# FFN2 gate and up weights as the stationary operand, two products a tile

## What was changed

For the gate and up chunks of the second FFN, the weights become stationary in tiles of 128x128, and the high and low parts of the 66 rows lie side by side in `u2_both` and move together, 132 columns. Each tile has two matmuls, of `w_hi` and of `w_lo`; the second adds low x low as well. The results come out with features on partitions, in two halves that VectorE sums with a reduction. The transposes of the hidden values go; 1/rms lies along the columns now, so it is spread over the partitions by one matmul with a diagonal matrix and applied by two multiplications a block. Each block's gate and up results take two banks each in place of one. The down chunks are computed as before.

```diff
-    u2_hi = after("u2_hi", [P, KD, M], F32R)
-    u2_lo = after("u2_lo", [P, KD, M], F32R)
+    u2_both = after("u2_both", [P, KD, 2, M], F32R)
+    u2_hi, u2_lo = u2_both[:, :, 0, :], u2_both[:, :, 1, :]
...
 ScalarE
             def silu2_of(b):
-                result, n = f"Ug{b}", up_width(b)
-                wait_full(act, result)
-                act.wait_ge(inverse2, 1)
-                if b >= 2:
-
-                    wait_read(act, f"Uu{b - 2}")
-                act.activation(silu2[:, b % 2, 0:n], bank_of(result)[0:M, 0:n], ACT.Silu,
-                               scale=stat[0:M, 28:29]).then_inc(read_of(result), 1)
-
-            def turned_hidden(b):
+                x = sg2[:, b % 2, 0:up_width(b) // P, :]
+                act.wait_ge(gate2_made, b + 1)
+                act.activation(x, x, ACT.Silu).then_inc(silu2_made, 1)
+
+            def top_hidden(b):
                 n = up_width(b) // P
-                wait_full(act, f"hh{b}")
-                act.activation(hid_hi2[:, 4 * b:4 * b + n, :], tiles(f"hh{b}", n, M), ACT.Copy).then_inc(hid2_top, 1)
+                act.wait_ge(hid2_made, b + 1)
+                act.activation(hid_hi2[:, 4 * b:4 * b + n, :], x_up2[:, b % 2, 0:n, :], ACT.Copy).then_inc(hid2_top, 1)
...
 VectorE
+            def sum_of_both(which, b, dst):
+
+                for r in range(-(-up_width(b) // HALF)):
+                    result = f"U{which}{b}_{r}"
+                    wait_full(dve, result)
+                    both = bank_of(result)[:, 0:4 * M].rearrange("p (t a m) -> p t m a", t=2, a=2)
+                    dve.tensor_reduce(dst[:, 2 * r:2 * r + 2, :], both, AX.X, ALU.add).then_inc(read_of(result), 1)
+                drain()
+
+            def gate2(b):
+                n = up_width(b) // P
+                sum_of_both("g", b, sg2[:, b % 2, :, :])
+                if b == 0:
+                    wait_full(dve, "spread")
+                    dve.tensor_copy(rinv2[:], bank_of("spread")[:, 0:M]).then_inc(read_of("spread"), 1)
+                    drain()
+                x = sg2[:, b % 2, 0:n, :]
+                dve.tensor_tensor(x, x, over_rows(rinv2[:], n), ALU.mult).then_inc(gate2_made, 1)
 
             def hidden(b):
-
-                result, n = f"Uu{b}", up_width(b)
-                wait_full(dve, result)
-                wait_read(dve, f"Ug{b}")
-                dve.scalar_tensor_tensor(hid_tok[:, b % 2, 0:n], bank_of(result)[0:M, 0:n], stat[0:M, 28:29],
-                                         silu2[:, b % 2, 0:n], ALU.mult, ALU.mult).then_inc(read_of(result), 1)
+                n = up_width(b) // P
+                x, s = x_up2[:, b % 2, 0:n, :], sg2[:, b % 2, 0:n, :]
+                dve.wait_ge(silu2_made, b + 1)
+                dve.tensor_tensor(s, s, over_rows(rinv2[:], n), ALU.mult)
+                sum_of_both("u", b, x_up2[:, b % 2, :, :])
+                dve.tensor_tensor(x, x, s, ALU.mult).then_inc(hid2_made, 1)
 
             def low_hidden(b):
                 n = up_width(b) // P
 
                 dve.wait_ge(hid2_top, b + 1)
                 where = (slice(None), slice(4 * b, 4 * b + n), slice(None))
-                dve.tensor_tensor(hid_lo2[where], tiles(f"hh{b}", n, M), hid_hi2[where].bitcast(F32),
-                                  ALU.subtract).then_inc(read_of(f"hh{b}"), 1)
+                dve.tensor_tensor(hid_lo2[where], x_up2[:, b % 2, 0:n, :], hid_hi2[where].bitcast(F32),
+                                  ALU.subtract).then_inc(hid2_split, 1)
...
 TensorE
-            def up_rows(kind, b):
-                result = {"G": "Ug", "V": "Uu"}[kind] + str(b)
-                if up_width(b) < N:
-                    rows_part((result,), f"{kind}{2 * b}", KD, u2_hi, u2_lo, 0, True, True)
-                else:
-                    for e in range(2):
-
-                        pe.wait_ge(u2_split, e + 1)
-                        rows_part((result,), f"{kind}{2 * b + e}", 4, u2_hi, u2_lo, 4 * e, e == 0, e == 1)
-
-            def turn_hidden(b):
-                wait_read(pe, f"Uu{b}")
-                turn_rows(f"hh{b}", hid_tok[:, b % 2, :], up_width(b) // P)
+            def up_cols(kind, b):
+
+                n, chunks = up_width(b) // P, 2 if up_width(b) == N else 1
+                kw = KD // chunks
+                for e in range(chunks):
+                    chunk = f"{kind}{2 * b + e}"
+                    pe.wait_ge(u2_split, e + 1 if chunks == 2 else 2)
+                    wait_split(chunk)
+                    top, low = parts(chunk, kw)
+                    for t in range(n):
+                        r, s = divmod(t, 2)
+                        result = f"U{'gu'[kind == 'V']}{b}_{r}"
+                        out = begin(result) if e == 0 and s == 0 else bank_of(result)
+                        out = out[:, s * 2 * M:(s + 1) * 2 * M].rearrange("p (a m) -> p a m", a=2)
+                        at = slice(t * P, (t + 1) * P)
+                        for k in range(kw):
+                            x = u2_both[:, kw * e + k, :, :]
+                            first, last = (e, s, k) == (0, 0, 0), (e, s, k) == (chunks - 1, 1, kw - 1)
+                            pe.matmul(out, top[:, k, at], x, start=first, stop=False)
+                            mm = pe.matmul(out, low[:, k, at], x, start=False, stop=last)
+                        if s and e == chunks - 1:
+                            end(mm, result)
+                    if e < chunks - 1:
+                        mm.then_inc(part_used, 1)
...
             for b in range(UPS):
-                up_rows("G", b)
+                up_cols("G", b)
+                if b == 0:
+
+                    pe.wait_ge(diagonal_made, 1)
+                    out = begin("spread")
+                    end(pe.matmul(out[:, 0:M], ones[0:M, :], diagonal[:], start=True, stop=True), "spread")
+                up_cols("V", b)
                 if b:
-                    turn_hidden(b - 1)
-                up_rows("V", b)
-                if b == UPS - 1:
-                    down_rows(2 * b - 2, 0)
-                    turn_hidden(b)
-                    down_rows(2 * b - 2, 1)
-                elif b:
                     down_rows(2 * b - 2)
+                if b and b < UPS - 1:
                     down_rows(2 * b - 1)
```

More of the change, by code:

```diff
@@ L168, in _results @@
     order += [("ot_0", 2), ("ot_1", 4)]
-    for b in range(UPS):
-        order += [(f"Ug{b}", (3, 6)[b % 2])] + [(f"hh{b - 1}", (b - 1) % 2)] * (b > 0) + [(f"Uu{b}", (5, 7)[b % 2])]
-    order += [(f"hh{UPS - 1}", (UPS - 1) % 2), ("D_0", 2), ("D_1", 4)]
+    order += [("spread", 2)]
+    for n in range(2 * UPS):
+        pair = ((3, 5), (6, 7), (0, 1))[n % 3]
+        order += [(f"U{'gu'[n % 2]}{n // 2}_{r}", pair[r]) for r in range(2 if n // 2 < UPS - 1 else 1)]
+    order += [("D_0", 2), ("D_1", 4)]
     used = [0] * 8
@@ L188, in _last_result @@
         return f"{chunk}_pair3" if chunk == f"d{BLK - 1}" else f"{chunk}_{KD - 1}"
-    if chunk[0] in "GVg":
-        return {"G": "Ug", "V": "Uu", "g": "gate"}[chunk[0]] + str(int(chunk[1:]) // 2)
+    if chunk[0] == "g":
+        return f"gate{int(chunk[1:]) // 2}"
+    if chunk[0] in "GV":
+        b = int(chunk[1:]) // 2
+        return f"U{'gu'[chunk[0] == 'V']}{b}_{int(b < UPS - 1)}"
     return {"kb0": "kb_1", "kb1": "kb_3", "vb0": "vb0_1", "vb1": "vb1_1", "ka0": "ka0_1", "va0": "va0_1",
@@ L338, in step_program @@
     after = Placed(nc, scratch_at)
-    silu2 = after("silu2", [M, 2, N])
-    hid_tok = after("hid_tok", [M, 2, N])
+    sg2 = after("sg2", [P, 2, 4, M])
+    x_up2 = after("x_up2", [P, 2, 4, M])
+    rinv2 = after("rinv2", [P, M])
+    diagonal = after("diagonal", [M, M])
     fo = after("fo", [M, D])
@@ L383, in step_program @@
         m_made, mt_top = sem("m_made"), sem("mt_top")
-        out_sq, out_sum, inverse2 = sem("out_sq"), sem("out_sum"), sem("inverse2")
+        out_sq, out_sum, diagonal_made = sem("out_sq"), sem("out_sum"), sem("diagonal_made")
         ho_made, u2_top, u2_split = sem("ho_made"), sem("u2_top"), sem("u2_split")
-        hid2_top = sem("hid2_top")
+        gate2_made, silu2_made, hid2_made = sem("gate2_made"), sem("silu2_made"), sem("hid2_made")
+        hid2_top, hid2_split = sem("hid2_top"), sem("hid2_split")
         root2_made = sem("root2_made")
@@ L933, in silu2_of @@
             def silu2_of(b):
-                result, n = f"Ug{b}", up_width(b)
-                wait_full(act, result)
-                act.wait_ge(inverse2, 1)
-                if b >= 2:
-                    wait_read(act, f"Uu{b - 2}")
-                act.activation(silu2[:, b % 2, 0:n], bank_of(result)[0:M, 0:n], ACT.Silu,
-                               scale=stat[0:M, 28:29]).then_inc(read_of(result), 1)
-            def turned_hidden(b):
+                x = sg2[:, b % 2, 0:up_width(b) // P, :]
+                act.wait_ge(gate2_made, b + 1)
+                act.activation(x, x, ACT.Silu).then_inc(silu2_made, 1)
+            def top_hidden(b):
                 n = up_width(b) // P
```

(76 more changed lines are left out.)

## The computation

```python
def _half_ffn(h, g_pre, g_post, w_gate, w_up, w_down):
    u = _rms(h, g_pre)
    f = (jax.nn.silu(u @ w_gate) * (u @ w_up)) @ w_down
    return h + 0.5 * _rms(f, g_post)
```

## Baseline

| what | before |
|---|---|
| times of three runs, us | 657.93, 674.52, 677.25 |
| profiled execution: time, and span of its slowest core, us | 657.93, 656.1 |
| spans of the eight cores, us | 651.5 to 656.1 |
| TensorE busy, share of the span | 638.8 us, 97% |
| VectorE busy | 414.3 us, 63% |
| ScalarE busy | 285.3 us, 43% |
| HBM read over the span | 107.32 MB |

### One profiled run, no edit

One profiled execution on the slowest core, in us unless ns is written; L12 is line 12 of the kernel. 1 busy time (PEld: TensorE's weight loads), 2 busy tenths in 40 slices (PEclk: granted clock), 3 DMA queues, 4 the chain that ended last, 5 costly groups with the idle time before them and its releaser, 6 DMA issues.

```text
span 656.1 us, 8689 instructions; the slowest of 8 cores (651.5 to 656.1 us)
## 1 busy us (share of the span) xinstructions
PE 638.8 (97%) x3566; PEld 514.5 (78%) x3566; DVE 414.3 (63%) x533; ACT 285.3 (43%) x344; POOL 180.6 (28%) x88
## 2 busy tenths in 40 slices
PE   9989999999999999999999999999999998999995
PEld 8767878888888878787889999999996655555573
DVE  4686262636363535354554499866669688998884
ACT  5732121212121212121211663585476657877773
POOL 0186353535354444444452510010410000000000
PEclk9989999999999999999999999999999999999999
DMA  7994314131323222222321122353499999999970
GB/s 194 274 316 136 128 65 129 64 127 66 117 76 107 87 96 97 86 107 77 115 74 64 67 119 94 126 196 93 146 302 252 318 344 329 336 339 346 340 268 16
DMA packets 20803, 108.83 MB, mean 166 GB/s; under 512 B 3584, under 2 KB 6658, under 8 KB 8666
## 3 DMA queue, kind: packets, MB, share of 16 engines
q1 hardware_dynamic: 19836, 105.50, 48.3%
q0 software_dynamic: 640, 2.10, 1.1%
q10 hardware_dynamic: 288, 0.68, 0.4%
HBM read 107.32 MB, written 0.95 MB: 165 GB/s over the span
## 4 chain that ended last, share of the span: by engine, by line
PE 82%; DVE 11%; DMA 2%; SPq 2%; POOL 1%; ACT 1%; issue 1%; DVEq 1%; POOLq 0%
PE bank L1451 26%; PE bank L1453 25%; PE bank L1452 25%; DVE hid_lo L1045 4%; DMA raw<-w_stream 2%; DVE w_lo L978 2%; SPq L498 1%; DVE x_up L1040 1%; DVE x_up L1035 1%; DVE f L1058 1%; POOL w_lo L568 1%; SPq L501 1%; PE bank L1688 1%; DVE hid_hi L1043 1%; PE bank L1573 1%
## 5 line engine op out<-in xcount | busy, mean ns | idle before, releaser
L568 POOL TENSOR_TENSOR w_lo<-raw,w_hi 128x1024 fp32r<-128x1024 f32 x64 | 161.8, 2549 | 201.7 <-ACT w_hi L623 201.7
L1451 PE MATMUL bank<-u_hi,w_hi 128*128 128x512 f32 (+2 forms) x464 | 167.7, 361 | 3.1 <-POOL w_lo L568 2.7
L1452 PE MATMUL bank<-u_lo,w_hi 128*128 128x512 f32 (+2 forms) x464 | 166.7, 359 | 0.0
L1453 PE MATMUL bank<-u_hi,w_lo 128*128 128x512 f32 (+2 forms) x464 | 166.6, 359 | 0.0
L623 ACT ACTIVATE w_hi<-raw 128x2048 fp32r<-128x2048 f32 x34 | 65.4, 1923 | 171.6 <-PE bank L1453 170.7
L978 DVE TENSOR_TENSOR w_lo<-raw,w_hi 128x1024 fp32r<-128x1024 f32 x88 | 103.4, 1219 | 17.7 <-ACT w_hi L633 17.4
L633 ACT ACTIVATE w_hi<-raw 128x1024 fp32r<-128x1024 f32 x88 | 88.3, 1055 | 37.0 <-PE bank L1453 36.6
L1451 PEld LDWEIGHTS bank<-u_hi,w_hi 128*128 128x128 f32 x464 | 87.9, 189 | 17.5 <-POOL w_lo L568 3.1
L1453 PEld LDWEIGHTS bank<-u_hi,w_lo 128*128 128x128 f32 x464 | 88.0, 190 | 12.8
L1452 PEld LDWEIGHTS bank<-u_lo,w_hi 128*128 128x128 f32 x464 | 88.0, 190 | 12.7
L1451 PE MATMUL bank<-hid_hi,w_hi 128*128 128x512 f32 (+1 forms) x192 | 72.5, 377 | 2.0 <-DVE f L1058 1.8
(11 more groups left out here) (257 smaller groups left out, 841.2 us busy)
## 6 DMA issues: line engine op xcount, KB each, us to landing
raw<-w_stream SPq DMA_DIRECT2D x78, 1024.0 KB, 9.1
raw_lane<-w_stream SPq DMA_DIRECT2D x5, 1024.0 KB, 18.5
raw_value<-w_stream SPq DMA_DIRECT2D x4, 1024.0 KB, 19.4
raw_late<-w_stream SPq DMA_DIRECT2D x3, 1024.0 KB, 19.8
raw_last<-w_stream SPq DMA_DIRECT2D x3, 1024.0 KB, 20.1
h<-x_t SPq DMA_DIRECT2D x3, 512.0 KB, 9.7
raw<-w_stream SPq DMA_DIRECT2D x6, 256.0 KB, 11.5
raw_once<-w_stream SPq DMA_DIRECT2D x1, 1024.0 KB, 9.8
```

Source lines behind the costliest of these rows:

```text
L568: done = pool.tensor_tensor(w_lo[:, i % HL, cols], w_raw(STREAM[i])[:, cols], w_hi[:, i % HL, cols].bitcast(F32), ALU.subtract)
L1451: pe.matmul(out, a_hi, x_hi, start=first, stop=False)
L1452: pe.matmul(out, a_hi, x_lo, start=False, stop=False)
L1453: return pe.matmul(out, a_lo, x_hi, start=False, stop=last)
```

## Forecast, written ahead of the run

The prediction took TensorE to bound the second FFN, where the change acts. To the profiled 657.9 us it added about 17 us for slower gate and up products and 3 us for waits: 678 us, between 666 and 766 us.

## On the chip

Run time went up by 6.4%.

| | before | after |
|---|---|---|
| median of ten runs, us | 666.25 (656.44 to 677.25) | 700.29 (697.83 to 780.25) |
| profiled execution: time, span, us | 657.93, 656.1 | 698.15, 696.3 |
| spans of the eight cores, us | 651.5 to 656.1 | 693.4 to 696.3 |
| mean granted TensorE clock of the cores | 0.995 to 0.999 | 0.956 to 0.960 |
| PE busy, us | 638.8 | 680.8 |

The changed kernel is slower by 6.4%: ratio 1.0637, 95% interval 1.0617 to 1.0657.

What follows compares the result with a forecast made beforehand.

Steps and rivals of the forecast that it cites:

- the bound of the second FFN: Second FFN: TensorE busy without a gap from 580 to 620 us, loads ahead, so a slower TensorE costs its full time.
- 0.111 us a product: Gate and up products: pace from load to load of 128x128 weights, giving 3.55 us a chunk.
- the 22 gate and up chunks at 78.1 us: Second FFN: 22 chunks of 32 narrow products at 3.55 us each, against 60.9 us before.
- about 17 us and 3 us for waits: Second FFN: 17 us more for gate and up products, plus 3 us for waits, added to the profiled 657.9 us.
- Products at the pace of plain float32: Rival, gate and up products: 0.225 us each, 704 taking 158 us, about 754 us in all; chance four in ten.
- Loads hidden at half the 0.111 us: Gate and up weight loads hide behind each other; VectorE's 18.0 us a block sets the pace, about 664 us; no separate chance.
- the 0.425 us assumed: VectorE in the second FFN: about eight new operations a block at some 0.425 us, with the splits 18.0 us a block.

## Review

### Why the prediction was right in its direction and wrong in its size

The main cause of the slowdown has two parts. The larger, some 26 of the 42 us (699.35 less 657.51), was not in the prediction: behind the merge, the stretch of short products and gaps ahead of the second FFN, TensorE's clock fell to half, and the narrow products that follow now left it there for some 55 us. The rest is that TensorE needs longer for the gate and up products, because the load of a 128x128 weight tile sets their pace.

- **What bounds the stage.** The prediction took TensorE as the bound of the second FFN. That held: it is busy without a gap from 556 to 628 us, while ScalarE waited 53.1 us in all for its gate and up products between 550 and 690 us.
- **The pace of a product.** The prediction took 0.111 us a product from eight loads of 128 columns elsewhere in the kernel. At full clock it measured 0.112 us, and 0.112 us with 66 columns, 0.12 us with 256. A fixed cost of a product is not the reason: in the kernel before, loads of 64 columns with one column moved each follow each other 0.03 us apart (32 in 1.03 us). So 704 products take 78.8 us at full clock, where the products they replace took 60.9 us: 18 us more, less about 1.4 us for the transposes that went. The Trainium skill, in "TensorE: Matmul & The Clock Gate", section "LDWEIGHTS (loading the stationary operand)", prices a load by its columns and not by its rows, at P / 1.2 ns for P columns; that makes an estimate of 106.7 ns for 128. The traces at full clock agree to within some 5 ns; at half clock the same product took 0.213 us, and there the measurement decides.
- **The step that failed.** The prediction priced the 22 gate and up chunks at 78.1 us, added "about 17 us and 3 us for waits" to the 657.9 us, and so took full clock for all of them; a loss of clock had no term, and no reason was given for leaving it out. On the profiled core the clock was at its half level from 556.4 to about 611 us. In that time 239 narrow products ran at 0.213 in place of 0.112 us, 24.3 us, and the first wide products at about 0.43 in place of 0.23 us, some 1.5 us more: 26 us. So the products priced at 78.1 us took about 103 us. One execution of the changed kernel shows the same between cores: in 697.83 us, one core kept a clock of 0.997 and had a span of 668.5 us, while the others, at 0.956 to 0.959, had 693.7 to 696.0 us.
- **That the clock is the cause** was shown by runs that keep it, or get it back soon, and leave the work in place. With 16 products of 512 columns ahead of the first gate chunk the kernel took 674.09 us at clocks of 0.997 to 0.999, extra work included. With 256 moving columns in the first block alone it took 674.04 us, and with 256 in nearly all gate and up products 676.41 us. With 66 columns, less work, it took 736.02 us, and the clock fell again in each of the last four blocks. The kernel before took 655.90 us beside them. So at full clock the change costs some 15 to 18 us: 18 us by the two faster of these runs, which hold some work of their own, and 15 us by the core of 668.5 us, where the cores of the kernel before had 653 us at the median. The prediction had 20 us.
- **What the engine did around the fall.** Ahead of it stood the merge: nine products of ones that the kernel's `keep_clock` puts in, eight small transposes, and gaps, the last of 0.86 us. The kernel before has the same merge. There the clock fell on three of eight cores in the profiled execution, on one of them while the engine stood idle ahead of the first gate product, and it was back after some 3 us of 512-column products. With 256 columns behind the merge, in the first block alone, it fell on six of eight cores and was back as soon. With 132 columns it fell on all eight, 0.4 to 2.4 us after those products began, and stayed down for 55 to 58 us of work without a gap, until the 512-column products of the first down chunk had run for some 3 us. So what was new is not the fall, which could be read on cores 0, 1 and 6 of the trace of before, but that nothing brought the clock back. The Trainium skill, in "TensorE: Matmul & The Clock Gate", section "Part 1: The HAM clock gate", says that the default state is throttled "and activity releases the throttle", with two levels, 1.2 and 2.4 GHz. The traces agree on the levels, 0.50 and 1.00; they show besides that an unbroken row of products kept TensorE busy without releasing it.
- **The rivals of the prediction.** Products at the pace of plain float32, 0.225 us and 754 us in all, did not come: 0.112 us at full clock excludes it. The 0.213 us of the slow stretch looks alike and has another cause, since the same products halve their time once the clock is back. The trace of before held a nearer row than the plain float32 ones: products of the rounded type with a fresh 128x128 tile and 256 moving columns start 0.12 us apart in it (421.77, 421.89, 422.01 us). That 700 us lies inside the predicted 666 to 766 us is luck: the upper part of the range was there for this rival. Loads hidden at half the 0.111 us, with VectorE as the bound, did not come either. VectorE's new operations took 0.428 to 0.433 us, near the 0.425 us assumed, and it had time to spare.

Left open: why the clock falls behind the merge on some cores and not on others, and why single cores of the changed kernel kept it; whether the narrow products make the fall itself likelier; and which part of the merge, its small products or its gaps, prepares it. No run took these apart.

### What to carry to other kernels

Price a product with few moving columns by the load of its stationary tile: here halving the columns, or nearly doubling them, left it at 0.112 to 0.12 us, so narrower moves bought nothing. Read the granted clock of each stretch next to the busy share, and on every core, because an engine that is busy without a gap can stand at half clock, and a short fall on some cores can become a long one after a change. When a change replaces wide products behind a stretch of short ones, ask what will bring the clock back, and try a few wide products there: 16 of them, under 4 us of work, brought the ratio to the kernel before from 1.0637 to 1.0280.

### What the runs showed of the hardware

- More work was faster: with 256 moving columns in place of 132 the kernel took 676.41 us in place of 699.35, and with 66 columns it took 736.02 us.
- Under 256-column products the clock came back from 0.50 to 1.00 with nothing wider between; under 132-column products behind the merge it stayed at 0.50 until the first down chunk, though 256 such products in a row kept a clock of 1.00 when it was there to begin with; under 66-column products it fell in each of the last four blocks, 3 to 6 us after they began.
- The record of a weight load of 128 columns is 192 ns long at full and 334 ns at half clock, and the pace of the products that it bounds goes from 0.112 to 0.213 us, so a busy engine issued these products at little over half the pace.
- The rounded float32 type showed no penalty for narrow moves in these runs: at full clock 66 and 132 columns both took 0.112 us, the pace of the load.
